# A norm's squares summed on VectorE, with one statistics matmul a norm, in a hybrid decoder layer

## What was changed

ScalarE now writes the squares in float32 into a ring of three buffers. VectorE adds the eight of a norm in seven dependent adds, the last of which writes bf16, and TensorE takes one matmul with the ones over that sum. VectorE does the adds at the norm's place in the list of steps, for all four norms. To make room, the two `mixed` buffers move into `actT` and `identf` into `lnM`. The matmuls that gather the layer norm's statistics stay as they were.

```diff
+NSQ = 3
...
+    sqf = [sb(f"sqf{i}", [128, SUBW], F32) for i in range(NSQ)]
+    sqsum = sb("sqsum", [128, SUBW], F32)
+    sqb = [sb(f"sqb{i}", [128, SUBW], BF16) for i in range(2)]
...
+    mixed = [flat[:, (20 + i) * SUBW:(21 + i) * SUBW] for i in range(2)]
-    mixed = [sb(f"mixed{i}", [128, SUBW], BF16) for i in range(2)]
...
-    identf = sb("identf_sb", [128, 128], F32)
+    identf = lnM[:, 0:128]
...
+    def sq_sums(i, c):
+
+        return 7 * i + max(c, 1)
...
# TensorE, step "norm"
-                for c in range(KC):
-                    q = SQ[st + (c,)]
-                    need.wait_ge(sq_done, q + 1)
-                    ins = t.matmul(ps[:, 0:n], lhsT=ones[:], rhs=bfr[q % NBF][:, 0:n], start=(c == 0), stop=(c == 7))
-                    if c < 7:
-                        ins.then_inc(sq_used, 1)
-                    else:
-                        ins.then_inc(full, 1)
+                i = NORM[st]
+                need.wait_ge(nsq_added, sq_sums(i, KC - 1))
+                t.matmul(ps[:, 0:n], lhsT=ones[:], rhs=sqb[i % 2][:, 0:n], start=True, stop=True).then_inc(full, 1)
...
# ScalarE, step "norm"
-                    q = SQ[st + (c,)]
+                    q = KC * i + c
                     need.wait_ge(*x_done(j, nn, s, c))
-                    if q >= NBF:
-                        need.wait_ge(*SQ_USED[q - NBF])
-                    a.activation(out=bfr[q % NBF][:, 0:n], in_=x_of(j, s)[:, c, :], func=AF.Square).then_inc(sq_done, 1)
+                    if q >= NSQ:
+                        need.wait_ge(nsq_added, sq_sums(*divmod(q - NSQ, KC)))
+                    a.activation(out=sqf[q % NSQ][:, 0:n], in_=x_of(j, s)[:, c, :], func=AF.Square).then_inc(nsq_done, 1)
...
# VectorE
-            if kind == "norm" and st[2] < 3:
+            if kind == "norm":
                 _, _, nn, s = st
                 n, sl, i = SUB_N[s], SUB_SL[s], NORM[st]
+
+                for c in range(1, KC):
+                    need.wait_ge(nsq_done, KC * i + c + 1)
+                    if sq_sums(i, c) > 1:
+                        need.wait_ge(nsq_added, sq_sums(i, c) - 1)
+                    if c == KC - 1 and i >= 2:
+                        need.wait_ge(*full_of(norms[i - 2]))
+                    v.tensor_tensor(out=(sqb[i % 2] if c == KC - 1 else sqsum)[:, 0:n],
+                                    in0=(sqf[KC * i % NSQ] if c == 1 else sqsum)[:, 0:n],
+                                    in1=sqf[(KC * i + c) % NSQ][:, 0:n], op=ALU.add).then_inc(nsq_added, 1)
+                if nn == 3:
+                    continue
                 need.wait_ge(rstd_done, i + 1)
```

More of the change, by code:

```diff
@@ L295, in build_program @@
     sq_used = sem("sq_used")
+    nsq_done = sem("nsq_done")
+    nsq_added = sem("nsq_added")
     rstd_done = sem("rstd_done")
@@ L320, in build_program @@
     for st in steps:
-        if st[0] in ("norm", "evac"):
+        if st[0] == "evac":
             for c in range(8):
@@ L329, in build_program @@
         st, c = lab[:-1], lab[-1]
-        if st[0] == "norm":
-            closes = BANK[st] if c == 7 else None
-        else:
-            closes = BANK[(("s1", "s2")[c % 2],) + st[1:]] if c >= 6 else None
+        closes = BANK[(("s1", "s2")[c % 2],) + st[1:]] if c >= 6 else None
         if closes is None:
@@ L522, in pe_program @@
                 need.wait_ge(mixed_done, m + 1)
-                t.matmul(ps[:], lhsT=w[:, g, 0:128], rhs=mixed[m % 2][:], start=True, stop=True).then_inc(full, 1)
+                t.matmul(ps[:], lhsT=w[:, g, 0:128], rhs=mixed[m % 2], start=True, stop=True).then_inc(full, 1)
             elif kind == "wo":
@@ L608, in act_program @@
                     q = SQ[st + (2 * c,)]
-                    need.wait_ge(*SQ_USED[q - NBF])
+                    if q >= NBF:
+                        need.wait_ge(*SQ_USED[q - NBF])
                     a.activation(out=bfr[q % NBF][:], in_=convo[:, c, :], func=AF.Copy).then_inc(sq_done, 1)
-                    need.wait_ge(*SQ_USED[q + 1 - NBF])
+                    if q + 1 >= NBF:
+                        need.wait_ge(*SQ_USED[q + 1 - NBF])
                     a.activation(out=bfr[(q + 1) % NBF][:], in_=convo[:, c, :], func=AF.Square).then_inc(sq_done, 1)
@@ L654, in dve_program @@
         need.wait_ge(c_ident, 16)
-        v.tensor_copy(out=ident[:], in_=identf[:]).then_inc(const_ready, 1)
+        v.tensor_copy(out=ident[:], in_=identf).then_inc(const_ready, 1)
         need.wait_ge(c_vecs, 16)
@@ L794, in dve_program @@
                 first = j == 0 and s == A
-                ins = v.scalar_tensor_tensor(out=mixed[m % 2][:], in0=src[:, 16:16 + SUBW], scalar=1.0 / 2 ** (g + 1),
+                ins = v.scalar_tensor_tensor(out=mixed[m % 2], in0=src[:, 16:16 + SUBW], scalar=1.0 / 2 ** (g + 1),
                                              in1=pbuf[s][:, g, 16:16 + SUBW], op0=ALU.mult, op1=ALU.subtract)
@@ L913, in sp_program @@
         need = Once(e)
-        e.dma_start(out=identf[:], in_=ident_d).then_inc(c_ident, 16)
+        e.dma_start(out=identf, in_=ident_d).then_inc(c_ident, 16)
         e.dma_start(out=vecs[:], in_=vecs_d).then_inc(c_vecs, 16)
```

## The program it belongs to

```python
def _rmsnorm(x, g):
    xf = x.astype(jnp.float32)
    r = lax.rsqrt(jnp.mean(xf * xf, axis=-1, keepdims=True) + RMS_EPS)
    return (xf * r).astype(x.dtype) * g

def _swiglu(h, w_gate, w_up, w_down):
    return (jax.nn.silu(h @ w_gate) * (h @ w_up)) @ w_down

# x: (4, 8192, 1024) float32, d_ff 2816
x = x + 0.5 * _swiglu(_rmsnorm(x, ffn1_norm), ffn1_w_gate, ffn1_w_up, ffn1_w_down)
h = _rmsnorm(x, mix_norm)
proj = h @ w_in
a, g, p = proj[..., :512], proj[..., 512:1024], proj[..., 1024:]
u = causal_depthwise_conv(a * sigmoid(g), width=31)
conv_out = silu(layernorm(u)) @ conv_pw
pool_out = multiscale_pool(p, windows=(2, 4, 8, 16))
x = x + concat([conv_out, pool_out], axis=-1) @ w_out
x = x + 0.5 * _swiglu(_rmsnorm(x, ffn2_norm), ffn2_w_gate, ffn2_w_up, ffn2_w_down)
y = _rmsnorm(x, final_norm)
```

## Where the time went without the edit

| what | before |
|---|---|
| time, median of 3 runs (lowest, highest) | 2762.84 us (2725.8, 3192.9) |
| the profiled execution's own time | 2724.69 us |
| span of its slowest core | 2723.2 us |
| TensorE (PE) matmul busy | 2525.6 us, 93% |
| VectorE (DVE) busy | 931.1 us, 34% |
| ScalarE (ACT) busy | 661.1 us, 24% |
| norm statistics matmuls, 272 | 98.6 us busy, 51.1 us idle before them |
| squares of the norms, 512 wide, 256 | 140.0 us busy |
| mean granted TensorE clock of the cores | 0.969 to 0.972 |

### One profiled run, no edit

One profiled execution on the slowest core, in us unless ns is written; L12 is line 12 of the kernel. 1 busy time (PEld: TensorE's weight loads), 2 busy tenths in 40 slices (PEclk: granted clock), 3 DMA queues, 4 the chain that ended last, 5 costly groups with the idle time before them and its releaser, 6 DMA issues.

```text
span 2723.2 us, 32471 instructions; the slowest of 8 cores (2717.1 to 2723.2 us)
## 1 busy us (share of the span) xinstructions
PE 2525.6 (93%) x11840; PEld 1114.9 (41%) x11840; DVE 931.1 (34%) x1310; ACT 661.1 (24%) x1065; POOL 296.5 (11%) x278
## 2 busy tenths in 40 slices
PE   4999987999999999799999999789999999979998
PEld 1444432444444443244444444334444444423443
DVE  1222346322332235522242224452234213463223
ACT  1202314301330132420141113332024012243012
POOL 1000031000000004000000001300000000310100
PEclk8999998999999999799999999899999999989999
DMA  8363331264565432235475444033537643403642
GB/s 140 49 122 58 55 49 16 40 104 66 101 151 85 74 49 40 43 52 88 63 163 101 76 73 67 1 55 61 89 53 156 96 66 56 62 10 46 96 68 69
DMA packets 197240, 197.94 MB, mean 73 GB/s; under 512 B 16608, under 2 KB 180704, under 8 KB 197088
## 3 DMA queue, kind: packets, MB, share of 16 engines
q0 software_dynamic: 177184, 162.02, 39.6%
q1 hardware_dynamic: 19904, 33.86, 3.9%
HBM read 341.08 MB, written 16.78 MB: 131 GB/s over the span
## 4 chain that ended last, share of the span: by engine, by line
PE 81%; DVE 6%; issue 4%; ACT 4%; DMA 4%; SPq 0%; DVEq 0%; POOL 0%; ACTq 0%; POOLq 0%
PE bank L435 41%; PE bank L448 21%; PE bank L490 5%; PE bank L534 4%; PE bank L459 4%; PE bank L468 2%; ACT bfr L553 2%; DMA x_sb<-xT 2%; DVE psc L786 1%; PE bank L420 1%; DMA wr<-ffn_w_up 1%; DVE tmpf L764 1%; DMA outT<-x_sb 1%; DVE dgr L676 1%; DVE hT_sb L696 1%
## 5 line engine op out<-in xcount | busy, mean ns | idle before, releaser
L435 PE MATMUL bank<-hT_sb,wr 128*128 128x512 bf16 (+1 forms) x5984 | 1238.6, 369 | 35.4 <-DVE hT_sb L696 18.4
L435 PEld LDWEIGHTS bank<-hT_sb,wr 128*128 128x128 bf16 x5984 | 561.0, 98 | 707.1 <-issue 51.1
L448 PE MATMUL bank<-actT_sb,wr 128*128 128x512 bf16 (+1 forms) x2992 | 616.7, 367 | 0.0
L713 DVE TENSOR_TENSOR actT_sb<-bank,tmpf 128x512 bf16<-128x512 f32 (+1 forms) x374 | 246.1, 661 | 939.3 <-PE bank L435 915.0
L574 ACT ACTIVATE tmpf<-bank 128x512 f32<-128x512 f32 (+1 forms) x374 | 214.5, 574 | 1263.3 <-PE bank L435 1263.1
L448 PEld LDWEIGHTS bank<-actT_sb,wr 128*128 128x128 bf16 x2992 | 280.0, 98 | 330.9 <-issue 0.7
L725 DVE SCALAR_TENSOR_TENSOR x_sb<-bank,x_sb 128x512 f32<-128x512 f32 x256 | 174.1, 690 | 358.5 <-PE bank L448 358.5
L553 ACT ACTIVATE bfr<-x_sb 128x512 bf16<-128x512 f32 x256 | 140.0, 618 | 219.8 <-PE bank L420 168.8
L696 DVE SCALAR_TENSOR_TENSOR hT_sb<-x_sb,vecs_sb,stt 128x512 bf16<-128x512 f32 x192 | 129.3, 746 | 161.0 <-ACT stt L566 161.0
L851 POOL DMA_DIRECT2D wr<-ffn_w_down x64 | 52.4, 820 | 890.6 <-PE bank L435 889.3
L420 PE MATMUL bank<-bfr,ones_sb 128*128 128x512 bf16 (+1 forms) x272 | 98.6, 396 | 51.1 <-ACT bfr L553 32.8
(11 more groups left out here) (66 smaller groups left out, 907.6 us busy)
## 6 DMA issues: line engine op xcount, KB each, us to landing
wr<-ffn_w_down POOLq DMA_DIRECT2D x32, 1024.0 KB, 9.4
wr<-ffn_w_gate POOLq DMA_DIRECT2D x31, 1024.0 KB, 10.8
wr<-ffn_w_up POOLq DMA_DIRECT2D x31, 1024.0 KB, 14.7
x_sb<-xT SPq DMA_DIRECT2D x64, 256.0 KB, 8.8
outT<-x_sb SPq DMA_DIRECT2D x64, 256.0 KB, 12.4
wr<-ffn_w_gate POOLq DMA_DIRECT2D x16, 768.0 KB, 8.7
wr<-ffn_w_up POOLq DMA_DIRECT2D x16, 768.0 KB, 11.6
wr<-ffn_w_down POOLq DMA_DIRECT2D x32, 384.0 KB, 9.6
```

Source lines behind the costliest of these rows:

```text
L435: ins = t.matmul(ps[:, 0:n], lhsT=w[:, k, fi * 128:(fi + 1) * 128], rhs=hT[:, k, sl], start=(k == 0), stop=(k == KC - 1))
L448: ins = t.matmul(ps[:, 0:n], lhsT=w[:, fl % 8, dl * 128:(dl + 1) * 128], rhs=actT[:, fl, sl], start=(fl == 0), stop=(fl == FCH - 1))
L713: v.tensor_tensor(out=actT[:, fl, sl], in0=bank[b][:, 0:n], in1=tmpf[k % NTMP][:, 0:n], op=ALU.mult).then_inc(bank_free[b], 1)
```

## Expected

TensorE, running its steps in program order, was taken to bound the kernel. About 106 us of waits for the adds and 42 us of lower clock gave 148 us on 2724.7: 2870 us predicted, range 2815 to 2920.

## Timing with the edit

New time over old: 1.0769, so slower.

| | before | with the change |
|---|---|---|
| median of 5 runs (lowest, highest) | 2732.61 us (2725.8, 3192.9) | 2997.42 us (2932.71, 3040.8) |
| ratio, with its 95% interval | | 1.0769 (1.0682 to 1.0855) |
| profiled execution, spans of the eight cores | 2717.1 to 2723.2 us | 2880.5 to 2957.9 us |

The kernel became slower by 7.7%, where 5.3% was forecast (2870 on 2724.7 us).

A forecast was written before the change was run, and what follows sets the result against it.

The forecast's parts named there:

- the chain: At the full norms, TensorE waits for seven serial adds on VectorE: about 106 us over four tiles.
- the clock: After TensorE idles at a norm, a granted clock of 0.57 over 3.5 us costs 1.5 us; 42 us for 28 norms.
- The direction: Whole kernel: slower by over 2%, chance 0.89.
- the dependent adds at 0.81 us: On VectorE at each norm: each add takes 707 ns and waits 0.10 us; seven take 5.7 us.
- the delay at a norm inside the up projections: TensorE goes on at about 749.85 instead of 746.56 us, 3.3 us later.
- VectorE's extra work: VectorE's 238 adds elsewhere were said to collide with little; no time was added for them.
- The other side: At norms, adds get ahead and hide behind TensorE's matmuls: some 3.2 us a norm back, about 2625 us; faster by over 2%: 0.05.

## Looking back

### Why the prediction was wrong: the chain was sized right, the clock too small

**The main cause.** TensorE runs its steps in program order, and the change makes it wait at every norm for a serial chain on VectorE: seven dependent float32 adds of 0.80 us, which can start only after VectorE has emptied the step ahead. At a norm inside the up projections TensorE goes on 6.77 us after its last work instead of 3.48. Over the kernel the norms' statistics hold TensorE for 259.2 us instead of 149.9: 109.3 us. These stand-stills also lower TensorE's clock (0.50 at the matmuls after such a norm), so that the other, unchanged matmuls take 64.5 us more on a core whose clock comes back each time. Such a core went from 2717.1 to 2880.5 us, 6.0%. On the slowest core the same matmuls took another 77.6 us, in stretches at a clock of 0.81 whose cause stays open; it sets the time, 7.7% by the measured ratio.

**The direction and the chain: right.** The forecast put the chain at 106 us, and 109.3 were measured. Of these, 9.8 are at the first norm of the kernel, which the forecast did not count, and 10.4 came back in other waits, so 98.9 us are left net. It read the dependent adds at 0.81 us from the pooling adds (0.80 measured), and the delay at a norm inside the up projections at 3.3 us (3.29 measured, 6.77 - 3.48). That the length of the chain matters was shown by shortening it: with four independent pair sums and four matmuls in place of seven dependent adds and one, such a norm took 4.55 us, the statistics 189.9 us and the kernel 2809.03 us.

**VectorE's extra work: right to count for nothing.** The forecast said that the adds "elsewhere collide with little". With the same seven adds put into the kernel before and nobody waiting for them, it took 2735.58 us, a ratio of 1.002.

**The clock: the step that failed.** The forecast reckoned "for 28 norms that is 42 us", 1.5 us a norm, from one pause whose clock came back after 3.5 us. On a core whose clock always came back it was 64.5 us; one norm inside the up projections lost 2.35 us, since after 3.5 us at 0.50 the next 4 us still stood at 0.85. Of the 64.5 us, 10.2 are in the matmuls of the output projections, whose norms the forecast left out of the clock. With the clock at 64.5 us alone the time would have come out near the forecast: that core took 2880.5 us, where 2870 were forecast. What carried it beyond is the second part: on some pairs of cores the clock came back after a norm not to 1.00 but to 0.81, for 100 us and more at a time, which cost another 77.6 us on the slowest core of the profiled execution. So the clock's term was 142.1 us there (64.5 + 77.6), not 42. The rows of before that the forecast rested on had no such stretch. That the clock falls because TensorE stands was shown by keeping it at work through 26 of the waits with matmuls whose results are thrown away: the norms' statistics held TensorE as long as in the change (258.6 us), the other matmuls came to within 14.1 us of the old kernel, no core fell behind, and the time was 2847.3 us, a ratio of 1.0435. So 4.35% stays when the clock is held at these norms, where a core whose clock came back each time lost 6.0% without; the rest, up to 7.7%, is the lag of the pairs, and that the added matmuls prevent it is not shown.

**The other side: an overlap that would not have paid by itself.** The forecast named as its rival that the adds get ahead of TensorE and hide behind its matmuls, at about 2625 us. Nothing got ahead: at a norm inside the up projections VectorE began its adds at 803.90 us, when TensorE had ended the work ahead at 803.12. Taking the one matmul two steps later made that overlap by hand: the wait for the sums fell from 240.1 to 71.6 us, but the kernel took 2783.17 us, since the scaled x now came later and TensorE waited 78.5 us for it, where it had waited 7.2 in the change and 18.4 before, and since the clock still fell (35.4 us in the other matmuls). So the 2625 was too hopeful: it counted the matmuls that were saved, and not what hangs on the sum.

**What stays open.** Why the clock of a pair of cores stays at 0.81 for so long. In all eleven measured executions of the change some cores lay behind at a lower clock, changing pairs and at times whole dies, and in none of the four with the waits filled. But there was none either in the four with the matmul taken later, where TensorE still stood for 71.6 and 78.5 us. Both of these ran on another chip than the repetition of the change, and the kernel before had cores with a lower clock in three of seven executions on the chip of the repetition, in one of nine on the other. So the link to the stand-stills is possible and not shown.

### What to carry to other kernels

Work taken off the bounding engine is not saved when that engine must wait in order for its replacement: compare the length of the chain that it then waits for, here 5.5 us of dependent adds behind the emptied bank, with the time the old work held it, here 3.5 us, and not the busy times. Price a stand-still of TensorE with the slower matmuls that follow it, which here cost 64.5 us on top of the 109.3 by which the statistics grew. Before hiding the wait by taking the result later, follow what hangs on the result: here the scaling did, and 71.3 of the 168.5 us saved came back as waits for the scaled x.

### What the runs showed of the hardware

The clock falls without a long stand-still. With four statistics matmuls spread over 4.55 us and no wait over 1.61 us the granted clock went to 0.50, the lower of its two levels (1.2 GHz), while eight matmuls spread over 3.64 us in the kernel before left it at 1.00, in the norm that begins at 742.92 us and after it:

```profile
743.00:746.50 3.50, 2.65 (x9) 1.00 1.15 288
746.50:750.00 3.50, 3.50 (x17) 1.00 1.10 216
```

The granted clock can also stay between those two levels. With the change, windows of TensorE after a norm on core 5, and in the last line a window on core 7, read:

```profile
833.00:837.00 4.00, 3.96 (x11) 0.57 0.10 38
837.00:841.00 4.00, 4.00 (x16) 0.81 0.01 2
...
860.00:870.00 10.00, 10.00 (x40) 0.81 0.99 126
920.00:940.00 20.00, 20.00 (x78) 0.81 0.63 79
...
860.00:870.00 10.00, 10.00 (x48) 1.00 0.20 26
```

TensorE is busy all the time in the windows from 837 us on, and 40 matmuls fit into 10 us on core 5 where 48 do at 1.00 on core 7. The Trainium skill, in "TensorE: Matmul & The Clock Gate", section "Part 1: The HAM clock gate (the "warmup" mystery)", describes a limiter of the peak current that takes a whole die to 13/16 of the clock (81.2%) once three of its cores run dense matmuls, and holds it while the load lasts. The level agrees with the 0.81 seen here. The condition does not: in the kernel before all eight cores ran dense matmuls with mean clocks of 0.969 to 0.972. The extent agrees at times: in the profiled execution of the change core 7, on the same die as core 5, stood at 1.00 from 860 to 900 us, but in one execution of the kernel before, of 3136.57 us, all four cores of a die had mean clocks of 0.816 to 0.823 and the other four 0.968 to 0.971.
